# Decoder layer on 8 cores, feed-forward: edge columns made in the down stretch, a tile's last statistics behind the next tile's first pair, the last two runs' affine on VectorE

## The chip, the cores and the metric

The kernel runs on all 8 cores of one Trainium2 chip, as one program that every core executes on its own part of the tokens; the cores don't exchange data. Cores 0 to 3 are one die, cores 4 to 7 the other. The metric is device time in microseconds (us) of the slowest core. Five engines work beside one another: TensorE (PE, with its weight loads as PEld), VectorE (DVE), ScalarE (ACT), GpSimd (POOL) and SyncE (SP), which here issues the DMAs.

## The reference

One layer of a decoder: layer norm and modulation, a joint projection into gated linear attention and sliding-window attention, an output projection with a residual and a layer norm, then the feed-forward, which is the part that the change touches:

```python
x  = layer_norm_affine(ALPHA * x + gate1 * (y @ w_o), ln1_g, ln1_b)
h2 = layer_norm(x) * (1.0 + scale2) + shift2
u  = h2 @ w_up                                     # 1024 -> 2 x 2816
up = jnp.pad(u, ((0, 0), (CONV_W - 1, 0), (0, 0)))
u  = conv_b + sum(conv_w[t] * up[:, t:t + S] for t in range(CONV_W))   # CONV_W = 3, causal
u_gate, u_val = jnp.split(u, 2, axis=-1)
f  = gelu(u_gate) * u_val
x  = layer_norm_affine(ALPHA * x + gate2 * (f @ w_down), ln2_g, ln2_b)
```

The batch is 4 x 8192 tokens of 1024 values. The convolution reaches two tokens back, so the first two columns of a tile of tokens need the last two columns of the tile before.

## The kernel before

A core computes 4096 tokens. The program has three parts: a pre-pass over 31 subtiles of 128 tokens, the mixer over 33 subtiles (to about 1640 us), and the feed-forward over 8 tiles of 512 tokens. This text is about the feed-forward.

**Up stretch.** For each tile i, 22 pairs p (unit `fup`). A pair is two chunks of 128 channels, a gate chunk and a value chunk; chunk c is number 2p or 2p+1, c0 to c43. TensorE makes a chunk in 8 matmuls of 128x512 (L997) into one of four PSUM banks, taken in turn. ScalarE copies the chunk's last two columns to `halo` and makes the first tap of the convolution, `acc<-bank,cb,cw`. VectorE adds the two other taps, L1746 and L1749, and the second of them (event `v_acc`) frees the bank. GpSimd adds the edge terms to columns 0 and 1 (L1975). ScalarE then makes the gelu of the gate chunk, and GpSimd the product `fbuf<-acc,acc` (L1966), which frees two of the five `acc` buffers. The `acc` buffers are shared with the down stretch and go round in turn.

**Edge columns.** `edge_` (L1732 to L1737) makes `edge` for the next tile in four small VectorE instructions from `halo` and `cw`. ScalarE waits for it (event `v_edge`) ahead of its first instruction of a tile, because that instruction writes a `halo`; GpSimd waits for it ahead of its first edge addition.

**Down stretch.** Eight units `fdown` (g = 0 to 7), each 22 matmuls (L1009) into one of two other banks: run s = g // 2 of 128 tokens, half g % 2 of the 1024 outputs. VectorE multiplies by `gate2` (L1766, which frees the bank) and adds ALPHA times the residual, in place, in `xb` (L1770). There are two `xb` buffers. When both halves of a run are there, VectorE makes its statistics (`fvar`: two of L1418 and one L1423), GpSimd 1/sigma in three small instructions (L1826 to L1830), ScalarE the normalization (`fnorm`, one pass over 1024 columns), GpSimd the scale and the shift of the affine (`fg` L1987, `fb` L1992, 1024 columns each), and SyncE stores the run and, when the store has landed, loads the residual of two runs later into the same `xb`.

**What sets the order.** `ffn_order` writes one list of units by hand. Each engine walks the list and executes the units that it has, in order; only semaphores bind the engines to each other. Before the change the list runs, at the turn from tile i-1 to tile i: `fdown` 7, `fvar` of run 3, `fedge` of tile i, then `fup` 0, 1 with `fnorm` of run 3 behind it, `fup` 2 with `fg`, `fup` 3 with `fb`.

## Time and profile before

| | |
|---|---|
| median of 3 runs | 2614.7 us (2613.18 to 2625.93) |
| profiled execution, span of the slowest core (core 2) | 2613.3 us |
| spans of the other cores | 2603.5 to 2611.8 us |
| TensorE busy in that span | 2356.4 us (90%) |
| VectorE, ScalarE, GpSimd busy | 72%, 58%, 43% |
| feed-forward, from the first `fup` of tile 0 on | about 970 us |

The times of the profile are those of one execution, from its first to its last instruction on the slowest core. The profile gives no time for that execution beside its span; the span lies 1.4 us under the median of the runs. An engine can be busy nearly all the time and still not set the end: what counts is which wait ends last ahead of the engine that works through.

### The profile page before, as it was taken

The numbers are of one execution on the slowest core, as the hardware profiler recorded it, in microseconds if no ns is written. First come the engines' busy times: TensorE is split into PE (matmuls) and PEld (weight loads), VectorE is DVE, ScalarE is ACT, GpSimd is POOL, SyncE is SP. The second block draws the span as 40 slices with busy tenths as digits, with TensorE's granted clock in tenths as the row PEclk, the third lists the DMA queues.
The fourth block names the chain that finished last, engine by engine and source line by source line (L and its number), as shares of the span: only waits on it lengthen the run. The fifth ranks groups of instructions, "written<-read, shape, count | busy, mean of one in ns | idle before, by whom it ended". The sixth has DMA issues, their size and how long they took to land.

```text
span 2613.3 us, 50619 instructions; the slowest of 8 cores (2603.5 to 2613.3 us)
## 1 busy us (share of the span) xinstructions
PE 2356.4 (90%) x14231; PEld 1170.0 (45%) x14486; DVE 1876.9 (72%) x3832; ACT 1524.0 (58%) x3289; POOL 1128.2 (43%) x1542
## 2 busy tenths in 40 slices
PE   1788879999999999999999993799999999999997
PEld 1333444544454445445544543344444444444443
DVE  3567647777777777777777774678787878778785
ACT  1666646666666666666666663455464746455462
POOL 3122053444344445434443441355555554555554
PEclk9899989999999999999999995899999999999999
DMA  9997122443422122200000034411111020211101
GB/s 176 164 184 140 41 89 40 78 64 61 70 50 50 25 50 49 45 22 34 34 34 18 34 114 131 144 59 57 61 42 68 33 81 25 73 49 49 49 33 49
DMA packets 75538, 174.38 MB, mean 67 GB/s; under 512 B 7465, under 2 KB 44841, under 8 KB 74578
## 3 DMA queue, kind: packets, MB, share of 16 engines
q1 hardware_dynamic: 48274, 128.10, 14.7%
q0 software_dynamic: 26992, 43.03, 12.2%
q8 instruction: 125, 2.05, 0.3%
q14 instruction: 147, 1.20, 0.2%
HBM read 180.03 MB, written 51.40 MB: 89 GB/s over the span
## 4 chain that ended last, share of the span: by engine, by line
PE 60%; DVE 14%; ACT 11%; issue 9%; DMA 3%; POOL 2%; DVEq 1%; ACTq 0%; another core or an unknown queue 0%; POOLq 0%; SPq 0%
PE bank L997 21%; PE bank L803 15%; PE bank L1009 11%; ACT P L1030 2%; DVE mrow L1557 2%; DVE bank L1552 2%; DMA w_ga<-w_ada 2%; DVE ya L1633 2%; ACT sq L1030 2%; ACT L1030 2%; PE bank L906 1%; PE bank L824 1%; ACT hp L1030 1%; DVE stats L1418 1%; DVE PTc L1645 1%
## 5 line engine op out<-in xcount | busy, mean ns | idle before, releaser
L997 PE MATMUL bank<-h2T,w_up 128*128 128x512 bf16 x2759 | 611.9, 381 | 24.0 <-DVE acc L1749 14.8
L997 PEld LDWEIGHTS bank<-h2T,w_up 128*128 128x128 bf16 x2816 | 275.7, 98 | 358.3 <-issue 31.4
L1009 PE MATMUL bank<-w_down_sb,fbuf 128*128 128x512 bf16 x1376 | 305.0, 379 | 1.8
L1746 DVE SCALAR_TENSOR_TENSOR acc<-bank,cw,acc 128x511 f32<-128x511 f32 x352 | 261.6, 743 | 44.6 <-ACT acc L1030 36.3
L1030 ACT ACTIVATE acc<-bank,cb,cw 128x512 f32<-128x512 f32 x352 | 272.1, 778 | 32.4 <-POOL fbuf L1966 30.6
L1749 DVE SCALAR_TENSOR_TENSOR acc<-bank,cw,acc 128x510 f32<-128x510 f32 x352 | 263.5, 749 | 37.0 <-DVE acc L1746 0.5
L1966 POOL TENSOR_TENSOR fbuf<-acc,acc 128x512 bf16<-128x512 f32 x176 | 223.9, 1272 | 32.0 <-ACT acc L1030 27.5
L1826 POOL TENSOR_TENSOR rn<-mv,small 128x1 f32<-128x1 f32 x162 | 37.1, 229 | 464.6 <-DVE mv L1423 463.6
L1009 PEld LDWEIGHTS bank<-w_down_sb,fbuf 128*128 128x128 bf16 x1408 | 136.9, 98 | 161.5 <-issue 0.6
L1030 ACT ACTIVATE halo<-bank 128x2 f32<-128x2 f32 x352 | 60.2, 171 | 229.0 <-PE bank L997 166.9
L1552 DVE COPY_PREDICATED bank<-cst,bank 128x256 f32<-128x256 int32 x264 | 110.9, 420 | 111.4 <-PE bank L906 111.3
L1975 POOL TENSOR_TENSOR acc<-acc,edge 128x2 f32<-128x2 f32 x352 | 68.5, 195 | 234.8 <-DVE acc L1749 205.2
L1030 ACT ACTIVATE P<-bank,negm 128x128 bf16<-128x128 f32 x528 | 149.7, 367 | 33.7 <-DVE negm L1563 33.2
L1928 POOL TENSOR_TENSOR ybf<-ya,tb 128x1024 bf16<-128x1024 f32 x33 | 77.6, 2351 | 205.3 <-DVE tb L1670 186.9
L1557 DVE TENSOR_REDUCE mrow<-bank 128x2 f32<-128x256 f32 x264 | 112.3, 425 | 27.9 <-DVE bank L1552 0.9
L1030 ACT ACT_TABLE_LOAD x69 | 88.5, 1283 | 72.5 <-DVE negm L1563 64.1
L957 PE MATMUL bank<-w_o_sb,yT 128*128 128x512 bf16 x496 | 122.8, 385 | 7.5 <-DVE acc L1749 4.1
L1418 DVE BATCH_NORM_STATS2 stats<-xr 128x6 f32<-128x512 f32 x194 | 123.6, 679 | 8.1 <-DMA xr<-x_pre 7.7
L803 PE MATMUL bank<-w_v,hT 128*128 128x512 bf16 x511 | 126.6, 385 | 1.4 <-issue 0.6
L803 PE MATMUL bank<-w_r,hT 128*128 128x512 bf16 x512 | 123.7, 379 | 0.8
L803 PE MATMUL bank<-w_gb,hT 128*128 128x512 bf16 x511 | 120.9, 379 | 0.9
L1914 POOL TENSOR_SCALAR Tm<-U,ecol 128x256 bf16<-128x256 f32 x132 | 119.9, 920 | 1.6 <-ACT ecol L1030 1.4
(251 smaller groups left out, 4762.6 us busy)
## 6 DMA issues: line engine op xcount, KB each, us to landing
xr<-x_main SPq DMA_DIRECT2D x33, 512.0 KB, 4.8
s_x<-xr SPq DMA_DIRECT2D x33, 512.0 KB, 3.9
xa<-s_x SPq DMA_DIRECT2D x33, 512.0 KB, 3.4
xb<-s_x SPq DMA_DIRECT2D x32, 512.0 KB, 3.4
out<-xb SPq DMA_DIRECT2D x32, 512.0 KB, 2.6
xr<-x_pre SPq DMA_DIRECT2D x31, 512.0 KB, 8.6
s_up<-w_up POOLq DMA_DIRECT2D x8, 1408.0 KB, 16.8
w_up<-s_up SPq DMA_DIRECT2D x11, 1024.0 KB, 9.6
```

The source lines that it names most:

```text
L803: m = te.matmul(bk[:, 0:rhs.shape[2]], lhsT=hTs[s % 2][:, kc, :], rhs=rhs[:, kc, :], start=(kc == 0), stop=(kc == KC - 1))
L957: m = te.matmul(bk[:, :], lhsT=yT[:, kc, :], rhs=w_o[:, kc, j * 512:(j + 1) * 512], start=(kc == 0), stop=(kc == KC - 1))
L997: m = te.matmul(bk[:, :], lhsT=w_up[c // 4][:, kc, (c % 4) * 128:(c % 4 + 1) * 128], rhs=h2T[:, kc, :], start=(kc == 0), stop=(kc == KC - 1))
L1009: m = te.matmul(bk[:, :], lhsT=fbuf[:, kk, s * 128:(s + 1) * 128], rhs=w_down[:, kk, half * 512:(half + 1) * 512], start=(kk == 0), stop=( ...
L1030: ac.activation(out=out, in_=in_, func=func, **kw).then_inc(s.sem, s.up(*event))
L1418: m = ve.bn_stats(out=st_[:, par, half, :], in_=x[:, half * 512:(half + 1) * 512])
L1552: done(ve.copy_predicated(out=cur, mask=pmask.bitcast(I32).unsqueeze(1).to_broadcast([128, 2, 128]), data=prev), v_cp, t, u, g)
L1557: done(ve.tensor_reduce(out=mrow[:, 8 * g + 2 * u:8 * g + 2 * u + 2], in_=cur, axis=mybir.AxisListType.X, op=ALU.max), v_cp, t, u, g, "m")
L1746: done(ve.scalar_tensor_tensor(out=a[:, 1:512], in0=bk[:, 0:511], scalar=cw[:, 1, c:c + 1], in1=a[:, 1:512], op0=ALU.mult, op1=ALU.add), v ...
L1749: done(ve.scalar_tensor_tensor(out=a[:, 2:512], in0=bk[:, 0:510], scalar=cw[:, 0, c:c + 1], in1=a[:, 2:512], op0=ALU.mult, op1=ALU.add), v ...
L1914: m = po.tensor_scalar(out=Tm[:, h, :], in0=U[:, h, :], scalar1=ecol[:, h:h + 1], scalar2=None, op0=ALU.mult)
L1966: done(po.tensor_tensor(out=fbuf[:, p, :], in0=ag[:, :], in1=av[:, :], op=ALU.mult), g_f, i, p)
```

## The change

1. `fedge` of tile i+1 stands in the down stretch of tile i, behind `fdown` 1, instead of ahead of the first `fup` of tile i+1.
2. At the turn from one tile to the next, `fvar` of run 3 stands behind `fup` 0 of the next tile instead of behind `fdown` 7. `fnorm`, `fg` and `fb` of run 3 stand behind `fup` 2, 3 and 4 instead of 1, 2 and 3.
3. In the last tile, runs 2 and 3 have their affine on VectorE: `center` makes (x - mean) * g in two halves, `affine` makes that * (1/sigma) + b in two halves. ScalarE's `fnorm` and GpSimd's `fg` and `fb` are gone for these two runs. SyncE stores each half when it is there, so a run has two stores.
4. In the last tile, the statistics of run 3's first half (`fhalf`) stand ahead of `fdown` 7, and `fvar` makes only those of the second half.

```diff
     for i in range(NTILE):
         more = i + 1 < NTILE
-        out += [("fedge", i, 0)] if i else []
         for p in range(0 if i else 5, 22):
             out.append(("fup", i, p))
             if i:
-                out += {1: [("fnorm", i - 1, 3)], 2: [("fg", i - 1, 3)], 3: [("fb", i - 1, 3)]}.get(p, [])
+                out += {0: [("fvar", i - 1, 3)], 2: [("fnorm", i - 1, 3)], 3: [("fg", i - 1, 3)], 4: [("fb", i - 1, 3)]}.get(p, [])
...
         for g in range(8):
+            if g == 7 and not more:
+                out.append(("fhalf", i, 3))
             out.append(("fdown", i, g))
-            if g % 2:
+            if g % 2 and (g < 7 or not more):
                 out.append(("fvar", i, g // 2))
-            elif g:
+                if g >= 5 and not more:
+                    out += [("fcen", i, g // 2), ("faff", i, g // 2)]
+            elif g % 2 == 0 and g and (g < 6 or more):
                 out += [(name, i, g // 2 - 1) for name in ("fnorm", "fg", "fb")]
             if more:
-                out += {0: [("fst", i + 1, 2)], 1: [("fln", i + 1, 2)], 2: [("fst", i + 1, 3)], 3: [("fxT", i + 1, 2), ("fln", i + 1, 3)],
+                out += {0: [("fst", i + 1, 2)], 1: [("fln", i + 1, 2), ("fedge", i + 1, 0)], 2: [("fst", i + 1, 3)], 3: [("fxT", i + 1, 2), ("fln", i + 1, 3)],
                         5: [("fxT", i + 1, 3)]}.get(g, [])
-    return out + [(name, NTILE - 1, 3) for name in ("fnorm", "fg", "fb")]
+    return out
...
+                elif name == "faff":
+                    k = 4 * i + a
+                    for half in range(2):
+                        cs = slice(half * 512, half * 512 + 512)
+                        sy.wait_ge(v_aff.sem, v_aff.of(i, a, half))
+                        sy.dma_start(out=out_d[k * 128:(k + 1) * 128, cs], in_=xbs[k % 2][:, cs]).then_inc(
+                            d_out[k % 2].sem, d_out[k % 2].landed(*((i, a) if half else (i, a, "first"))))
...
+            def half_(i, s):
+
+                after(v_dn, i, 2 * s)
+                key = ("out", i, s)
+                done(ve.bn_stats(out=stats3[:, nidx3[key] % 2, 0, :], in_=xbs[(4 * i + s) % 2][:, 0:512]), v_stat, key, "first")
+
             def out(i, s):
                 after(v_dn, i, 2 * s + 1)
-                norm(("out", i, s), xbs[(4 * i + s) % 2], stats3, mv3, nidx3, norms3)
+                norm(("out", i, s), xbs[(4 * i + s) % 2], stats3, mv3, nidx3, norms3, (1,) if (i, s) == (NTILE - 1, 3) else (0, 1))
+
+            def center(i, s):
+                if s == 2:
+                    after(d_late, 2)
+                par = nidx3[("out", i, s)] % 4
+                after(v_stat, ("out", i, s))
+                for half in range(2):
+                    cs = slice(half * 512, half * 512 + 512)
+                    x = xbs[(4 * i + s) % 2][:, cs]
+                    done(ve.scalar_tensor_tensor(out=x, in0=x, scalar=mv3[:, par, 0:1], in1=ln3[:, 0, cs], op0=ALU.subtract, op1=ALU.mult), v_cen, i, s, half)
+
+            def affine(i, s):
+                par = nidx3[("out", i, s)] % 4
+                after(g_rstd, ("out", i, s), 1)
+                for half in range(2):
+                    cs = slice(half * 512, half * 512 + 512)
+                    x = xbs[(4 * i + s) % 2][:, cs]
+                    after(v_cen, i, s, half)
+                    done(ve.scalar_tensor_tensor(out=x, in0=x, scalar=rn3[:, par, 1:2], in1=ln3[:, 1, cs], op0=ALU.mult, op1=ALU.add), v_aff, i, s, half)
```

In the order of instructions (names as in the rows of the trace, with the number of the buffer): VectorE at the turn from tile 0 to tile 1, before.

```order
L1766 TENSOR_TENSOR acc_181<-bank,gate_186 128x512
L1770 SCALAR_TENSOR_TENSOR xb_176<-xb_176,acc_181 128x512
L1418 BN_STATS stats_194<-xb_176 128x6 x2
L1423 BN_AGGR mv_195<-stats_194 128x2
L1732 TENSOR_TENSOR edge<-halo_190,cw 128x44
L1733 TENSOR_TENSOR edge<-halo_190,cw 128x44
L1735 TENSOR_TENSOR edge<-edge 128x44
L1737 TENSOR_TENSOR edge<-halo_190,cw 128x44
L1746 SCALAR_TENSOR_TENSOR acc_182<-bank,cw,acc_182 128x511
L1749 SCALAR_TENSOR_TENSOR acc_182<-bank,cw,acc_182 128x510
L1746 SCALAR_TENSOR_TENSOR acc_183<-bank,cw,acc_183 128x511
L1749 SCALAR_TENSOR_TENSOR acc_183<-bank,cw,acc_183 128x510
```

The same place after the change. The two statistics rows now stand behind the two chunks of `fup` 0, and the four edge rows are gone from here.

```order
L1778 TENSOR_TENSOR acc_181<-bank,gate_186 128x512
L1782 SCALAR_TENSOR_TENSOR xb_176<-xb_176,acc_181 128x512
L1758 SCALAR_TENSOR_TENSOR acc_182<-bank,cw,acc_182 128x511
L1761 SCALAR_TENSOR_TENSOR acc_182<-bank,cw,acc_182 128x510
L1758 SCALAR_TENSOR_TENSOR acc_183<-bank,cw,acc_183 128x511
L1761 SCALAR_TENSOR_TENSOR acc_183<-bank,cw,acc_183 128x510
L1428 BN_STATS stats_194<-xb_176 128x6 x2
L1435 BN_AGGR mv_195<-stats_194 128x2
L1758 SCALAR_TENSOR_TENSOR acc_184<-bank,cw,acc_184 128x511
L1761 SCALAR_TENSOR_TENSOR acc_184<-bank,cw,acc_184 128x510
```

GpSimd in the up stretch of tile 1, before, from the product of pair 1 on.

```order
L1966 TENSOR_TENSOR fbuf<-acc_182,acc_183 128x512
L1975 TENSOR_TENSOR acc_180<-acc_180,edge 128x2
L1987 TENSOR_TENSOR xb_176<-xb_176,ln_199 128x1024
L1975 TENSOR_TENSOR acc_181<-acc_181,edge 128x2
L1966 TENSOR_TENSOR fbuf<-acc_184,acc_180 128x512
L1975 TENSOR_TENSOR acc_182<-acc_182,edge 128x2
L1992 TENSOR_TENSOR xb_176<-xb_176,ln_199 128x1024
L1975 TENSOR_TENSOR acc_183<-acc_183,edge 128x2
L1966 TENSOR_TENSOR fbuf<-acc_181,acc_182 128x512
L1975 TENSOR_TENSOR acc_184<-acc_184,edge 128x2
L1975 TENSOR_TENSOR acc_180<-acc_180,edge 128x2
L1966 TENSOR_TENSOR fbuf<-acc_183,acc_184 128x512
```

After, again from the product of pair 1 on. The scale (L1987, now L2024) and the shift (L1992, now L2029) of the last run each come two edge additions and one product later.

```order
L2003 TENSOR_TENSOR fbuf<-acc_182,acc_183 128x512
L2012 TENSOR_TENSOR acc_180<-acc_180,edge 128x2
L2012 TENSOR_TENSOR acc_181<-acc_181,edge 128x2
L2003 TENSOR_TENSOR fbuf<-acc_184,acc_180 128x512
L2012 TENSOR_TENSOR acc_182<-acc_182,edge 128x2
L2024 TENSOR_TENSOR xb_176<-xb_176,ln_199 128x1024
L2012 TENSOR_TENSOR acc_183<-acc_183,edge 128x2
L2003 TENSOR_TENSOR fbuf<-acc_181,acc_182 128x512
L2012 TENSOR_TENSOR acc_184<-acc_184,edge 128x2
L2029 TENSOR_TENSOR xb_176<-xb_176,ln_199 128x1024
L2012 TENSOR_TENSOR acc_180<-acc_180,edge 128x2
L2003 TENSOR_TENSOR fbuf<-acc_183,acc_184 128x512
```

VectorE in the last tile, before, from the first half of run 3 on; the program ends behind it.

```order
L1766 TENSOR_TENSOR acc_184<-bank,gate_186 128x512
L1770 SCALAR_TENSOR_TENSOR xb_176<-xb_176,acc_184 128x512
L1766 TENSOR_TENSOR acc_180<-bank,gate_186 128x512
L1770 SCALAR_TENSOR_TENSOR xb_176<-xb_176,acc_180 128x512
L1418 BN_STATS stats_194<-xb_176 128x6 x2
L1423 BN_AGGR mv_195<-stats_194 128x2
```

After: L1788 is the statistics of the first half, L1802 is `center` and L1811 is `affine`. They stand for what ScalarE and GpSimd did behind the end of VectorE's work.

```order
L1778 TENSOR_TENSOR acc_184<-bank,gate_186 128x512
L1782 SCALAR_TENSOR_TENSOR xb_176<-xb_176,acc_184 128x512
L1788 BN_STATS stats_194<-xb_176 128x6
L1778 TENSOR_TENSOR acc_180<-bank,gate_186 128x512
L1782 SCALAR_TENSOR_TENSOR xb_176<-xb_176,acc_180 128x512
L1428 BN_STATS stats_194<-xb_176 128x6
L1435 BN_AGGR mv_195<-stats_194 128x2
L1802 SCALAR_TENSOR_TENSOR xb_176<-xb_176,mv_195,ln_199 128x512 x2
L1811 SCALAR_TENSOR_TENSOR xb_176<-xb_176,rn_196,ln_199 128x512 x2
```

## Rows read from the trace of the kernel before

**Rows 1.** The page: busy time, share of the span and instructions of each engine.

```profile
PE 2356.4 (90%) x14231; PEld 1170.0 (45%) x14486; DVE 1876.9 (72%) x3832; ACT 1524.0 (58%) x3289; POOL 1128.2 (43%) x1542
```

**Rows 2.** The cores: span and mean granted TensorE clock.

```profile
core 1: 2611.8 us, clock 0.975
```

**Rows 3.** Waits, core 2, feed-forward: who for whom, total us, times, longest.

```profile
ACT halo L1030 <- DVE edge L1737: 60.6, 7, 9.6
...
PE bank L997 <- DVE acc L1749: 12.2, 7, 2.7
```

**Rows 4.** The same waits on core 1.

```profile
PE bank L997 <- DVE acc L1749: 11.1, 7, 1.7
```

**Rows 5.** Timeline, TensorE, core 2: start, duration, engine, line, tiles, count, [idle before].

```profile
1781.63 69.23 PE L997 MATMUL bank<-h2T,w_up 128*128 128x512 bf16 x314 [1.65 <-DVE acc L1749]
...
2252.69 70.91 PE L997 MATMUL bank<-h2T,w_up 128*128 128x512 bf16 x314 [2.71 <-DVE acc L1749]
```

**Rows 6.** Busy time by stretch, core 2, engines in order, PEclk before DMA share.

```profile
2240.00:2256.00 16.00, 13.24 (x55) 5.58 (x54) 10.88 (x18) 5.11 (x11) 6.35 (x9) 0.91 0.28 99
```

**Rows 7.** Timeline, all engines, core 2: tile 0's down stretch into tile 1's up.

```profile
1772.91 7.07 PE L997 MATMUL bank<-h2T,w_up 128*128 128x512 bf16 x31
...
1774.13 2.06 DVE L1770 SCALAR_TENSOR_TENSOR xb<-xb,acc 128x512 f32<-128x512 f32 x1
...
1776.30 1.29 DVE L1418 BATCH_NORM_STATS2 stats<-xb 128x6 f32<-128x512 f32 x2
...
1777.86 0.21 DVE L1732 TENSOR_TENSOR edge<-halo,cw 128x44 f32<-128x44 f32 x1
...
1778.89 0.17 ACT L1030 ACTIVATE halo<-bank 128x2 f32<-128x2 f32 x1 [8.50 <-DVE edge L1737]
...
1779.87 0.75 DVE L1746 SCALAR_TENSOR_TENSOR acc<-bank,cw,acc 128x511 f32<-128x511 f32 x1 [1.07 <-ACT acc L1030]
...
1780.73 0.75 DVE L1749 SCALAR_TENSOR_TENSOR acc<-bank,cw,acc 128x510 f32<-128x510 f32 x1
...
1797.07 0.78 ACT L1030 ACTIVATE acc<-bank,cb,cw 128x512 f32<-128x512 f32 x1 [1.21 <-POOL fbuf L1966]
...
1798.81 0.75 DVE L1749 SCALAR_TENSOR_TENSOR acc<-bank,cw,acc 128x510 f32<-128x510 f32 x1
```

**Rows 8.** Timeline, all engines, core 2: inside tile 0's down stretch.

```profile
1748.54 0.69 DVE L1766 TENSOR_TENSOR acc<-bank,gate 128x512 f32<-128x512 f32 x1 [1.55 <-PE bank L1009]
...
1749.34 0.69 DVE L1770 SCALAR_TENSOR_TENSOR xb<-xb,acc 128x512 f32<-128x512 f32 x1
...
1754.09 1.37 DVE L1770 SCALAR_TENSOR_TENSOR xb<-xb,acc 128x512 f32<-128x512 f32 x1
1754.87 0.64 POOL L1826 TENSOR_TENSOR rn<-mv,small 128x1 f32<-128x1 f32 x1
```

**Rows 9.** Timeline, all engines, core 2: the end of the program.

```profile
2596.14 1.88 DVE L1770 SCALAR_TENSOR_TENSOR xb<-xb,acc 128x512 f32<-128x512 f32 x1 [3.25 <-DMA xb<-s_x]
...
2597.94 0.68 DVE L1766 TENSOR_TENSOR acc<-bank,gate 128x512 f32<-128x512 f32 x1
2598.73 2.05 DVE L1770 SCALAR_TENSOR_TENSOR xb<-xb,acc 128x512 f32<-128x512 f32 x1
...
2600.88 1.29 DVE L1418 BATCH_NORM_STATS2 stats<-xb 128x6 f32<-128x512 f32 x2
2602.26 0.21 DVE L1423 BATCH_NORM_AGGREGATE mv<-stats 128x2 f32<-128x12 f32 x1
2602.68 0.19 POOL L1826 TENSOR_TENSOR rn<-mv,small 128x1 f32<-128x1 f32 x1 [2.46 <-DVE mv L1423]
2603.01 0.55 POOL L1828 TENSOR_TENSOR rn<-rn,small 128x1 f32<-128x1 f32 x1
...
2607.96 2.34 POOL L1992 TENSOR_TENSOR xb<-xb,ln 128x1024 f32<-128x1024 f32 x1
```

**Rows 10.** DMA issues in the last 53 us: count, KB each, median us to landing.

```profile
out<-xb SPq DMA_DIRECT2D x4, 512.0 KB, 2.6
```

More of the change, by code:

```diff
@@ L1412, in mod, with norm @@
                 done(ve.tensor_scalar(out=modcol[:, 1, :], in0=modcol[:, 1, :], scalar1=1.0, scalar2=None, op0=ALU.add), v_one, "col")
-            def norm(key, x, st_, mv_, index, keys):
+            def norm(key, x, st_, mv_, index, keys, halves=(0, 1)):
                 par, depth = index[key] % 2, mv_.shape[1]
-                for half in range(2):
+                for half in halves:
                     m = ve.bn_stats(out=st_[:, par, half, :], in_=x[:, half * 512:(half + 1) * 512])
@@ L1422, in norm @@
                 after(v_stat, key, "half")
+                if halves == (1,):
+                    after(v_stat, key, "first")
                 done(ve.bn_aggr(out=mv_[:, index[key] % depth, :], in_=st_[:, par, :, :].rearrange("p a b -> p (a b)")), v_stat, key)
@@ L1770, in down @@
                 done(ve.scalar_tensor_tensor(out=x, in0=x, scalar=float(ALPHA), in1=tmp[:, :], op0=ALU.mult, op1=ALU.add), v_dn, i, g)
+            def half_(i, s):
+                after(v_dn, i, 2 * s)
+                key = ("out", i, s)
+                done(ve.bn_stats(out=stats3[:, nidx3[key] % 2, 0, :], in_=xbs[(4 * i + s) % 2][:, 0:512]), v_stat, key, "first")
             def out(i, s):
                 after(v_dn, i, 2 * s + 1)
-                norm(("out", i, s), xbs[(4 * i + s) % 2], stats3, mv3, nidx3, norms3)
+                norm(("out", i, s), xbs[(4 * i + s) % 2], stats3, mv3, nidx3, norms3, (1,) if (i, s) == (NTILE - 1, 3) else (0, 1))
[16 more added lines that the diff above has]
+                    done(ve.scalar_tensor_tensor(out=x, in0=x, scalar=rn3[:, par, 1:2], in1=ln3[:, 1, cs], op0=ALU.mult, op1=ALU.add), v_aff, i, s, half)
             units = {"Gb": Gb_, "GT": GT_, "ln": ln, "xT": xT, "kv": kv, "z": z, "sc": sc, "A": A_, "U": U_, "qb": qb, "D": D_, "q": q, "k": k, "o": o_, "pt": pt, "pv": pv,
                      "ga": ga, "wo": wo, "ln1": ln1, "fmod": mod3_, "fst": ln3_, "fxT": xT3, "fhalo": halo_, "fedge": edge_, "fup": up,
-                     "fdown": down, "fvar": out}
+                     "fdown": down, "fhalf": half_, "fvar": out, "fcen": center, "faff": affine}
             for name, s, a in DVE_MIX:
```

4 lines of the change are left out of this document (2 added, 2 removed).

## The prediction, made before the changed kernel ran

> **What bounds the kernel now.** I read the page first, then the cores, the waits, TensorE's timeline, and last the timeline of all engines at two places. The page says that TensorE is busy for 90% of the span [rows 1]. So the question is where TensorE stands still, and what runs when it has ended. In the feed-forward TensorE's timeline has only one kind of gap: one per turn of a tile, seven in all, each put down to VectorE's second tap. The waits add them up to 12.2 us on core 2 and 11.1 us on core 1 [rows 3, 4]. Six of core 2's seven are 1.6 us and one is 2.71 us; behind that one TensorE took 70.91 us for the 40 chunks for which it took 69.23 us behind the others [rows 5]. The granted clock of the stretch around it is 0.91 [rows 6]: behind that wait TensorE ran for a while at the lower of its two levels, 1.2 instead of 2.4 GHz, and that cost 1.68 us. Behind the 1.6 us gaps it cost nothing. Core 2 is the profiled one, with 2613.3 us; core 1 has 2611.8 us [rows 2].
>
> Rows 7 show why TensorE waits. It starts tile 1's chunks at 1772.91, makes four in 7.07 us, and asks for its fifth bank at 1779.98 (its gap of 1.65 us ends at 1781.63 [rows 5]); from there a chunk takes 69.23 / 40 = 1.73 us. The bank comes when VectorE has ended c0's second tap, at 1780.73 + 0.75 = 1781.48. VectorE was free of the down stretch at 1774.13 + 2.06 = 1776.19; then it made statistics from 1776.30 and edge from 1777.86, ScalarE got on at 1778.89 after 8.50 us for edge, and the first tap could start at 1779.87 [rows 7]. ScalarE waits 60.6 us in seven places for edge [rows 3].
>
> **Part 1 and 2, the turn.** Without statistics and edge ahead of it, ScalarE can take c0 as soon as it is full: 1772.91 + 1.73 + about 0.4 (an estimate; even 1 us more changes nothing) = 1775.0, done by 1776. VectorE then is the later one, at 1776.2. The two taps take 0.86 + 0.75 us from the start of one to the end of the other [rows 7], and chunks follow each other every 1.51 us. So c0's bank is free at 1777.9, 2.1 us ahead of its need, and c1's at 1779.4, needed at 1781.7. Now come the statistics, 1.56 us (1776.30 to 1777.86 [rows 7]): c2's bank is free at 1782.6 instead of 1781.1, needed at 1783.4, 0.8 us ahead; c3's 1.0 us ahead. After that VectorE gains 0.2 us a chunk. The stall is gone, and what is late next has 0.8 us to spare.
>
> The second place to look at is the ring of five acc buffers, since GpSimd's scale and shift (2.3 us each [rows 9]) hold up the products that free them. Before, the shift made ScalarE wait 1.21 us for the product of pair 3, until 1797.07, and c11's bank came at 1798.81 + 0.75 = 1799.56 [rows 7]; TensorE asked for it, four chunks on, at 1781.63 + 11 x 1.73 = 1800.66, so 1.1 us were left. After the change, in us behind the tile's start: ScalarE's normalization, 1.2 us, stands at 12.8 to 14.0; c6's first tap is at 14.0 and its second ends at 16.5, wanted at 17.4. On GpSimd the product of pair 2 runs from 17.0 to 18.3, the scale to 20.8, the product of pair 3 to 22.1, the shift to 24.6, the product of pair 4 to 26.0. ScalarE can then make c13's first tap, 26.1 to 26.9, and VectorE's second ends at 28.6, wanted at 7.07 + 13 x 1.73 = 29.5. These are estimates, worked forward with the durations of the rows, good to some 0.3 us. So 0.6 to 0.9 us are left at both places: no stall, but little room.
>
> At the fifth turn the residual came late, and VectorE was free about 1.1 us later than at the others. There c2's bank would be 0.3 us late, so 0.3 to 0.4 us stay of 2.71 + 1.68.
>
> Edge itself now stands behind fdown 1. VectorE has 1.55 us of idle time there, up to 1748.54 [rows 8], and the four instructions take about 0.95 us (1777.86 to 1778.79). They are hidden by that wait for the next 4.8 us of matmuls; were the cover gone, the multiply that frees a bank would be 0.95 us later, and TensorE asks for that bank only a whole fdown later. SyncE's store of run 3 and the load behind it come one pair (3.5 us) later, and that residual is wanted in the down stretch some 60 us on: nothing.
>
> Sum for the turns: core 2, 12.2 + 1.7 - 0.4 = 13.5 us; core 1, which had no such fifth turn, 11.1 us.
>
> **Part 3 and 4, the end.** TensorE's last result reaches VectorE at 2597.94; then follow a multiply, an addition that takes 2.05 us, statistics from 2600.88, their aggregate at 2602.26, 1/sigma from 2602.68, ScalarE's pass, and GpSimd's two sweeps, the last from 2607.96 to 2610.30 [rows 9]. The store takes 2.6 us to land [rows 10], and with its issue the span is full. After the change, step by step on core 2's clock:
> - The addition takes 0.69 us, as at 1749.34 [rows 8], where GpSimd is not sweeping: it ends at 2599.42 instead of 2600.78. Run 2's sweeps, which lay beside it, are gone.
> - Half of the statistics is already made: 0.69 us, so the aggregate stands at 2600.3 to 2600.5.
> - center, two halves of 0.69 us (the same form of instruction, one column scalar and two inputs of 512 columns from SBUF): 2600.6 to 2602.0. Beside it GpSimd makes the first two of the 1/sigma instructions, which the aggregate starts 0.42 us after its own start and which end 0.33 + 0.55 us later (2602.26, 2602.68, 2603.01 [rows 9]): 2601.6.
> - affine, two halves: 2602.05 to 2603.4, if nothing stands against it.
>
> Something does. GpSimd's first 1/sigma instruction takes 0.19 us [rows 9], but 0.64 us where VectorE's addition with two inputs from SBUF ran beside it, and it ended with that one: 1754.87 + 0.64 against 1754.09 + 1.37 [rows 8]. center has two such inputs. Then each of the two GpSimd instructions waits for a half of center, the second ends at about 2602.8, and affine runs from 2602.9 to 2604.25. I take this, as the row shows the same pair of engines; the other end is 2603.4. The Trainium skill, in "SBUF — State Buffer", section "Who interferes with whom", says that such an instruction of VectorE and a reading one of GpSimd exclude each other for their whole length; by that rule the end is 2604.25, without it 2603.4, and the trace agrees with it (0.64 us against 0.19).
>
> Gain to the last store's issue: 2610.30 - 2604.25 = 6.05 us. Against it stands run 2's center and affine, 2.8 us and a wait for 1/sigma, now in VectorE's queue ahead of fdown 6. That queue has the wait for the residual to hide them: run 3's residual arrives at 2596.14 [rows 9]. By the same steps affine of run 2 ends at about 2595.9, the addition of fdown 6 at 2597.4 and fhalf at 2598.2, 0.25 us behind the 2597.94 at which the last multiply could start. 0 to 0.7 us, I take 0.25. The last store has half the bytes: at most 0.6 us sooner, and I take 0.1. The Trainium skill, "DMA: Bandwidth & Descriptors", on the two cost components, gives a fixed part of about 2.0 us and one by bytes; by it half a run saves 0.6 us, an estimate, while no row here has a store of 256 KB. Sum for the end: 5.9 us, from 5.2 to 7.4.
>
> **The sum.** Core 2: 2613.3 - 13.5 - 5.9 = 2593.9 us. Core 1: 2611.8 - 11.1 - 5.9 = 2594.8 us, now the slowest. Against the profiled span of 2613.3 that is -18.5 us (0.7%). The profile's span lies 1.4 us under the median of the runs, and I take the same difference for both: 2614.7 - 18.5 = 2596.2 us.
>
> **Rivals.**
> - The stall moves. Statistics at c2 or the late shift at c13 need more than the 0.6 to 0.9 us that I find, and TensorE waits about 1 us per tile there. For it: the room is no more than 0.9 us, and ScalarE already waits there 1.21 us for products [rows 7]. Against it: before the change the same scale and shift passed with 1.1 us left. 7 us less: 2603.
> - The end gains nothing: run 2's extra work on VectorE, the residual of run 3 and the exclusion above make the last multiply late, or half stores land late. For it: VectorE waits there for the residual, to 2596.14. Against it: 5.9 us would have to be lost in a chain of which I know each row. 2602.
> - Slower: the wait grows past 2.7 us at every turn, and each then draws the clock down as the fifth did: 2.71 + 1.68 = 4.4 us in place of 1.75. The place is c6 to c13, the point from which it decides is GpSimd's scale or shift holding a product 3.3 us longer than I find (2.7 plus the 0.6 in hand), more than a whole sweep. 7 x (4.4 - 1.75) - 5.9 = +12.7: 2627.
> - The change doesn't do what it says: the four edge instructions delay the bank of fdown 3, or ScalarE still waits at the turn. The event is then long past, and VectorE's idle time covers them; such a case would give about 2605 and stands in the moved stall's chance.
>
> **How the numbers follow.** Forecast 0.78, moved stall 0.12, no gain at the end 0.06, slower 0.04. The range goes down to 2591.5 (end without exclusion and with a sooner landing, 1.5 us; all of core 2's stalls on the slowest core, 2.4 us; rest for the runs' spread) and up to 2603.5, which takes in the two partial cases. A measurement of this kernel can tell about 0.5%, 13.1 us, from no change: 2601.6 divides faster from same. The partial cases, 2602 and 2603, lie just on the side of same. Faster 0.80, same 0.16, slower 0.04.
>
> **What would show it.** In the profile of the changed kernel TensorE's timeline from 1700 us on has no gap over 0.5 us at the turns, and no wait of ScalarE for edge; the wait of TensorE for the second tap falls from 12.2 us to under 1. Statistics stand between c1 and c3. At the end two additions of 0.7 us, center and affine of 0.69 us a half, 1/sigma stretched to about 2 us by center, and the last store issued about 7.5 us behind TensorE's last matmul, not 13.5. Wrong it would be made by a gap of a new kind at c6 to c17, by an addition of over 1 us at the end, or by a store that lands later than 2.6 us.

## The result, and the profile after

The changed kernel takes 0.9917 of the time of the kernel before (95% interval 0.9899 to 0.9935), which is 2593 us against the median of 2614.7 us, or 21.7 us less. The profiled execution took 2593.49 us, with a span of 2591.9 us on its slowest core, core 0. Executions in which one die ran at a lower granted clock are left out of the ratios in this text.

I forecast 2596.2 us, with a range from 2591.5 to 2603.5 us. The time lies in the range, on its fast side, and both terms of the sum turned out larger than I had them: the turns between the tiles and the end of the program.

The page, and the cores (columns as in [rows 1] and [rows 2]; after the change core 0 is the slowest, so its rows stand for those of core 2 before):

```profile
PE 2360.6 (91%) x14231; PEld 1170.5 (45%) x14486; DVE 1882.5 (73%) x3840; ACT 1524.8 (59%) x3287; POOL 1124.1 (43%) x1538
```

The span of the slowest core, with its mean granted clock (the other seven took from 2584.0 to 2591.4 us):

```profile
core 0: 2591.9 us, clock 0.973
```

The waits of the feed-forward on core 0 (who for whom, total us, times, longest), which answer to [rows 3]:

```profile
ACT halo L1040 <- PE bank L1007: 186.7, 255, 4.6
...
DVE xb L1782 <- DMA xb<-s_x: 25.7, 15, 2.5
...
PE bank L1007 <- DVE acc L1761: 0.2, 1, 0.2
```

The row of ScalarE waiting for edge is gone, and TensorE waits for the second tap in one place for 0.2 us, where it waited seven times for 12.2 us. That one place lies in tile 0, ahead of the first turn. ScalarE now waits for TensorE's banks, as it should where TensorE sets the pace. TensorE's timeline has no gap at all from 1706 us to its end.

The turn from tile 0 to tile 1 on VectorE, core 0 (start, duration, engine, line, tiles, count, [idle before]), which answers to [rows 7]:

```profile
1774.79 2.06 DVE L1782 SCALAR_TENSOR_TENSOR xb<-xb,acc 128x512 f32<-128x512 f32 x1
1776.77 0.74 DVE L1758 SCALAR_TENSOR_TENSOR acc<-bank,cw,acc 128x511 f32<-128x511 f32 x1
1777.62 0.75 DVE L1761 SCALAR_TENSOR_TENSOR acc<-bank,cw,acc 128x510 f32<-128x510 f32 x1
...
1779.13 0.75 DVE L1761 SCALAR_TENSOR_TENSOR acc<-bank,cw,acc 128x510 f32<-128x510 f32 x1
1779.79 1.27 DVE L1428 BATCH_NORM_STATS2 stats<-xb 128x6 f32<-128x512 f32 x2
...
1781.30 0.72 DVE L1758 SCALAR_TENSOR_TENSOR acc<-bank,cw,acc 128x511 f32<-128x511 f32 x1
```

VectorE comes out of the down stretch at 1774.79 + 2.06 = 1776.85 and is in the first tap at once. Two chunks, then the statistics from 1779.79 to the next tap at 1781.30, 1.5 us, then the chunks again.

The length of a tile is best read between the first `gate2` multiplications of two tiles. VectorE waits for TensorE there, so they give TensorE's pace, and no modelled end of a matmul is in them. Before, core 2, tiles 0 and 1:

```profile
1739.12 0.69 DVE L1766 TENSOR_TENSOR acc<-bank,gate 128x512 f32<-128x512 f32 x1 [1.13 <-PE bank L1009]
...
1856.60 0.69 DVE L1766 TENSOR_TENSOR acc<-bank,gate 128x512 f32<-128x512 f32 x1 [1.06 <-PE bank L1009]
```

After, core 0, tiles 6 and 7:

```profile
2434.17 0.69 DVE L1778 TENSOR_TENSOR acc<-bank,gate 128x512 f32<-128x512 f32 x1 [1.06 <-PE bank L1019]
...
2549.31 0.69 DVE L1778 TENSOR_TENSOR acc<-bank,gate 128x512 f32<-128x512 f32 x1 [2.48 <-PE bank L1019]
```

| from one tile's first down result to the next (us) | before, core 2 | before, core 1 | after, core 0 |
|---|---|---|---|
| tiles 0 to 4, each | 117.48 | 117.49 | 115.67 to 115.75 |
| tile 4 to 5 | 120.30 | 117.48 | 115.75 |
| tile 5 to 6 | 117.49 | 117.48 | 115.75 |
| tile 6 to 7 | 116.87 | 116.88 | 115.14 |
| sum of the seven | 824.6 | 821.8 | 809.6 |
| from the last tile's to the end of the span | 49.59 | 49.56 | 42.59 |
| first down result of tile 0, at | 1739.1 | 1740.4 | 1739.8 |

The spans are printed to 0.1 us, so times to the end of the span are good to 0.05 us, here and below. A turn lost 1.73 us before (117.48 against 115.75) and loses nothing now. The sum over the seven turns fell by 15.0 us where the fifth turn had been a bad one (core 2) and by 12.2 us where not (core 1). At the fifth turn VectorE comes out of the down stretch 1.1 us late on some cores, 4.3 us behind the tile's start instead of 3.2. After the change it did so on cores 1, 2, 4 and 5: their fifth tiles took 115.88 to 115.90 us, so at most 0.15 us is left of the loss. Core 0, in the table, was not late there. The end fell by 7.0 us. The spans of two cores also differ by when the feed-forward gets going: tile 0's first down result came anywhere from 1729.5 to 1740.4 us on the eight cores before, and from 1731.8 to 1739.8 us after, in a part of the program that is the same in both. From core 2 before to core 0 after: +0.6 - 15.0 - 7.0 = -21.4 us, the difference of the spans 2613.3 and 2591.9.

The end of the program, core 0, which answers to [rows 9]:

```profile
2577.83 1.42 DVE L1802 SCALAR_TENSOR_TENSOR xb<-xb,mv,ln 128x512 f32<-128x512 f32 x2
...
2579.82 1.42 DVE L1811 SCALAR_TENSOR_TENSOR xb<-xb,rn,ln 128x512 f32<-128x512 f32 x2 [0.58 <-POOL rn L1865]
...
2581.16 0.68 DVE L1778 TENSOR_TENSOR acc<-bank,gate 128x512 f32<-128x512 f32 x1
2581.95 0.69 DVE L1782 SCALAR_TENSOR_TENSOR xb<-xb,acc 128x512 f32<-128x512 f32 x1
2582.74 0.69 DVE L1788 BATCH_NORM_STATS2 stats<-xb 128x6 f32<-128x512 f32 x1
2583.36 0.67 DVE L1778 TENSOR_TENSOR acc<-bank,gate 128x512 f32<-128x512 f32 x1
2584.14 0.69 DVE L1782 SCALAR_TENSOR_TENSOR xb<-xb,acc 128x512 f32<-128x512 f32 x1
2584.94 0.69 DVE L1428 BATCH_NORM_STATS2 stats<-xb 128x6 f32<-128x512 f32 x1
2585.80 0.21 DVE L1435 BATCH_NORM_AGGREGATE mv<-stats 128x2 f32<-128x12 f32 x1 [0.17 <-DVE stats L1428]
2586.12 1.41 DVE L1802 SCALAR_TENSOR_TENSOR xb<-xb,mv,ln 128x512 f32<-128x512 f32 x2
2586.22 0.70 POOL L1863 TENSOR_TENSOR rn<-mv,small 128x1 f32<-128x1 f32 x1 [5.59 <-DVE mv L1435]
2587.07 0.88 POOL L1865 TENSOR_TENSOR rn<-rn,small 128x1 f32<-128x1 f32 x1
...
2588.12 1.42 DVE L1811 SCALAR_TENSOR_TENSOR xb<-xb,rn,ln 128x512 f32<-128x512 f32 x2 [0.58 <-POOL rn L1865]
```

The stores, their size and the median time to landing, against 2.6 us for 512 KB in [rows 10]:

```profile
out<-xb SPq DMA_DIRECT2D x2, 512.0 KB, 2.7
...
out<-xb SPq DMA_DIRECT2D x4, 256.0 KB, 2.0
```

### The profile page after: what moved, and what is told of

It reads as the page before. It is cut to its first block, busy times and chain, and to the rows that moved or that the text cites. A ratio compares the mean times of both kernels' runs of the same rounds, so it can differ in the third digit from the quotient of the medians.

```text
span 2591.9 us, 50630 instructions; the slowest of 8 cores (2584.0 to 2591.9 us)
## 1 busy us (share of the span) xinstructions
PE 2360.6 (91%) x14231; PEld 1170.5 (45%) x14486; DVE 1882.5 (73%) x3840; ACT 1524.8 (59%) x3287; POOL 1124.1 (43%) x1538
## 3 DMA queue, kind: packets, MB, share of 16 engines
q8 instruction: 125, 2.05, 0.3%
## 4 chain that ended last, share of the span: by engine, by line
PE 63%; DVE 12%; ACT 10%; issue 9%; DMA 3%; POOL 2%; DVEq 1%; ACTq 0%; SPq 0%; another core or an unknown queue 0%; POOLq 0%
PE bank L1007 22%; PE bank L813 15%; PE bank L1019 11%; ACT P L1040 2%; DVE mrow L1569 2%; DVE bank L1564 2%; DMA w_ga<-w_ada 2%; DVE ya L1645 2%; ACT sq L1040 2%; ACT L1040 2%; PE bank L736 1%; PE bank L834 1%; PE bank L916 1%; PE bank L754 1%; ACT hp L1040 1%
```

## The experiments

The theory: (a) at each turn VectorE's statistics (1.56 us) and edge (0.93 us), and ScalarE's first pass of 1.07 us that could only start behind edge, stood one behind another ahead of the first second tap, and TensorE ran out of its four banks; (b) at the end a chain of GpSimd and ScalarE passes behind VectorE was replaced by a shorter one on VectorE; the two add up. The rivals: the wait at the turn was only moved to another chunk or depends on one part alone; the end got shorter only because of the turns; GpSimd's instructions in the last run are slow by themselves; half stores bring nothing.

### Each part alone

`e_turn` has the new order at the turns and the old end:

```diff
-        out += [("fedge", i, 0)] if i else []
...
-                out += {1: [("fnorm", i - 1, 3)], 2: [("fg", i - 1, 3)], 3: [("fb", i - 1, 3)]}.get(p, [])
+                out += {0: [("fvar", i - 1, 3)], 2: [("fnorm", i - 1, 3)], 3: [("fg", i - 1, 3)], 4: [("fb", i - 1, 3)]}.get(p, [])
...
-                out.append(("fvar", i, g // 2))
+                if g < 7 or not more:
+                    out.append(("fvar", i, g // 2))
...
-                out += {0: [("fst", i + 1, 2)], 1: [("fln", i + 1, 2)], 2: [("fst", i + 1, 3)], 3: [("fxT", i + 1, 2), ("fln", i + 1, 3)],
+                out += {0: [("fst", i + 1, 2)], 1: [("fln", i + 1, 2), ("fedge", i + 1, 0)], 2: [("fst", i + 1, 3)], 3: [("fxT", i + 1, 2), ("fln", i + 1, 3)],
```

> Only the turn between tiles is changed (edge in the down stretch, statistics behind the first pair, normalization, scale and shift a pair later); the last tile ends as before. Theory (the two parts add up): tiles of 115.75 us instead of 117.48, as in the changed kernel, the fifth too, and 49.6 us from the last tile's first down result to the end; 12 to 15 us shorter, ratio about 0.9947. Rival (most of the gain comes from the end, the turns only move the wait): tiles stay above 117 us and the ratio above 0.997.

Measured: ratio 0.9939 (0.9918 to 0.9960). Tiles of 115.67 to 115.75 us on all cores, 115.75 to 115.91 us for the fifth, and 49.54 to 49.66 us at the end.

`e_tail` is the changed kernel with the old turns:

```diff
+        out += [("fedge", i, 0)] if i else []
...
-                out += {0: [("fvar", i - 1, 3)], 2: [("fnorm", i - 1, 3)], 3: [("fg", i - 1, 3)], 4: [("fb", i - 1, 3)]}.get(p, [])
+                out += {1: [("fnorm", i - 1, 3)], 2: [("fg", i - 1, 3)], 3: [("fb", i - 1, 3)]}.get(p, [])
...
-            if g % 2 and (g < 7 or not more):
+            if g % 2:
...
-                out += {0: [("fst", i + 1, 2)], 1: [("fln", i + 1, 2), ("fedge", i + 1, 0)], 2: [("fst", i + 1, 3)], 3: [("fxT", i + 1, 2), ("fln", i + 1, 3)],
+                out += {0: [("fst", i + 1, 2)], 1: [("fln", i + 1, 2)], 2: [("fst", i + 1, 3)], 3: [("fxT", i + 1, 2), ("fln", i + 1, 3)],
```

> Only the end of the last tile is changed (affine of runs 2 and 3 on VectorE in halves, half of the statistics ahead, two stores); the turns are as before. Theory: tiles of 117.48 us, and 42.65 us instead of 49.6 from the last tile's first down result to the end: 7 us shorter, ratio about 0.9973. Rival (the end only got shorter because the turns shifted the residual loads): more than 44 us there.

Measured: ratio 0.9968 (0.9955 to 0.9982). Tiles of 117.46 to 117.51 us, the fifth from 117.48 to 120.29 us (and on core 2 the sixth 117.67 us), and at the end 42.60 to 42.93 us on seven cores, 43.35 us on core 0, where the last store took 2.7 us to land instead of 2.1. So the end is shortened by itself. The two ratios multiplied give 0.9907, well inside the interval of the whole change. The interval of either part alone reaches past 0.995; that of the whole change doesn't.

This run also says something of the slow stretch behind the fifth turn. VectorE was late there on cores 0, 1, 3 and 6, and TensorE waited 2.69 to 2.71 us on all four, as on core 2 before. On cores 1 and 6 it then ran slow, with tiles of 120.02 and 120.29 us. On cores 0 and 3 it did not, with tiles of 118.61 us. Core 0:

```profile
2249.63 69.23 PE L1008 MATMUL bank<-h2T,w_up 128*128 128x512 bf16 x314 [2.71 <-DVE acc L1762]
```

The 40 chunks take 69.23 us, against 70.91 us behind the same wait in [rows 5]. The granted clock is 1.00 from 2250 to 2253 us here, and was 0.50 from 2253 to 2256 us on core 2 before. So such a wait can bring the clock down and doesn't always; what decides it stays open.

### Which part of the turn it is

`e_edge` moves edge alone; statistics, normalization, scale and shift stay where they were:

```diff
-        out += [("fedge", i, 0)] if i else []
...
-                out += {0: [("fst", i + 1, 2)], 1: [("fln", i + 1, 2)], 2: [("fst", i + 1, 3)], 3: [("fxT", i + 1, 2), ("fln", i + 1, 3)],
+                out += {0: [("fst", i + 1, 2)], 1: [("fln", i + 1, 2), ("fedge", i + 1, 0)], 2: [("fst", i + 1, 3)], 3: [("fxT", i + 1, 2), ("fln", i + 1, 3)],
```

> Of the turn only the edge columns are moved, statistics stay ahead of the next tile. Theory (edge costs twice: 0.93 us on VectorE, and ScalarE's first pass of 1.07 us comes only behind it): VectorE is free at 3.3 us behind the tile's start, statistics to 4.95, taps of the first chunk to 6.6, bank wanted at 6.9: no wait, tiles of 115.75 to 116.0 us; only the fifth, whose residual is late by 1.1 us, keeps 0.8 to 1.0 us. Rival (each part gives the share of its own time on VectorE): 0.8 us of the 1.73 us stay, tiles of 116.55 us.

Measured: 115.67 to 115.75 us for nearly all tiles of all cores. The fifth is 115.74 us on four cores and 116.52 to 116.57 us on the four others, and core 1 has one more of 116.54 us, its first. These are just the turns at which VectorE was 1.1 us late. TensorE's timeline of core 1 shows the two waits, and nearly no other:

```profile
1782.90 69.23 PE L996 MATMUL bank<-h2T,w_up 128*128 128x512 bf16 x320 [0.70 <-DVE acc L1748]
...
2246.81 69.23 PE L996 MATMUL bank<-h2T,w_up 128*128 128x512 bf16 x320 [0.63 <-DVE acc L1748]
```

So edge alone takes 1.73 us out of a turn, though VectorE spends 0.93 us on it. The rest was ScalarE's first pass, which no longer stands behind VectorE's work but runs beside it. On core 2 of this run:

```profile
1774.70 0.17 ACT L1029 ACTIVATE halo<-bank 128x2 f32<-128x2 f32 x1 [4.57 <-PE bank L996]
...
1777.55 0.73 DVE L1745 SCALAR_TENSOR_TENSOR acc<-bank,cw,acc 128x511 f32<-128x511 f32 x1
```

ScalarE starts while VectorE is still in the down stretch, and the first tap follows the statistics at once. The two items together, 0.93 + 1.07 = 2.0 us, are 0.3 us more than what a turn lost. So an ordinary turn loses nothing, and one that is 1.1 us late keeps 0.8.

`e_stats` moves the statistics (with normalization, scale and shift) and leaves edge at the turn:

```diff
-                out += {1: [("fnorm", i - 1, 3)], 2: [("fg", i - 1, 3)], 3: [("fb", i - 1, 3)]}.get(p, [])
+                out += {0: [("fvar", i - 1, 3)], 2: [("fnorm", i - 1, 3)], 3: [("fg", i - 1, 3)], 4: [("fb", i - 1, 3)]}.get(p, [])
...
-                out.append(("fvar", i, g // 2))
+                if g < 7 or not more:
+                    out.append(("fvar", i, g // 2))
```

> Of the turn only the statistics (and normalization, scale, shift) are moved, the edge columns stay ahead of the next tile. Theory: edge ends at 4.3 us behind the tile's start, ScalarE's first pass at 5.3, taps of the first chunk at 7.0 against 6.9, so 0.2 us of wait, and then the statistics push the third chunk to 11.6 us against 10.4: about 1.0 to 1.2 us of wait in all, tiles of 116.7 to 117.0 us, and TensorE's longer wait stands at the seventh chunk, not at the fifth. Rival (each part gives its own share): 0.2 us stay, tiles of 115.95 us.

Measured: 116.76 to 116.86 us a tile, 117.8 to 117.95 us for the fifth on seven of the eight cores (and 117.83 us for the fourth on core 7). The wait stands where the theory put it. TensorE and VectorE at the first turn of core 3:

```profile
1776.56 10.59 PE L998 MATMUL bank<-h2T,w_up 128*128 128x512 bf16 x48
...
1780.50 0.20 DVE L1738 TENSOR_TENSOR edge<-halo,cw 128x44 f32<-128x44 f32 x1
1780.80 0.17 ACT L1031 ACTIVATE halo<-bank 128x2 f32<-128x2 f32 x1 [6.75 <-DVE edge L1738]
...
1781.78 0.75 DVE L1747 SCALAR_TENSOR_TENSOR acc<-bank,cw,acc 128x511 f32<-128x511 f32 x1 [1.07 <-ACT acc L1031]
...
1784.82 1.28 DVE L1419 BATCH_NORM_STATS2 stats<-xb 128x6 f32<-128x512 f32 x2
...
1787.15 0.75 DVE L1750 SCALAR_TENSOR_TENSOR acc<-bank,cw,acc 128x510 f32<-128x510 f32 x1
...
1788.05 4.26 PE L998 MATMUL bank<-h2T,w_up 128*128 128x512 bf16 x19 [0.90 <-DVE acc L1750]
```

TensorE fills six chunks in 10.59 us and then waits 0.90 us for the second tap of 1787.15, that of the third chunk, which had the statistics ahead of it. Another 0.16 us of waiting lies inside the row, in its modelled end, as told further down; together they are the 1.0 us by which a tile is longer than 115.75. The 0.2 us that I expected at the fifth chunk come to less than 0.1. Moving 1.5 us of work by two chunks bought 0.7 us (117.48 to 116.8); moving 0.9 us of work out of the turn bought 1.73. What the statistics' move adds on top of edge's is only at the late turns, 0.65 us each (116.54 to 115.89). Both rivals by shares of VectorE's time fall with these two runs (they asked for 116.55 and 115.95 us).

### How much room is left at the ring of acc buffers

`e_pad2` and `e_pad4` put 2 and 4 more GpSimd additions, on a scratch tile, ahead of the shift of run 3:

```diff
             def shift(i, s):
+                if s == 3:
+                    for j in range(4):
+                        after(*((g_pad, i, j - 1) if j else (g_out, i, s, "g")))
+                        done(po.tensor_tensor(out=pad[:, :], in0=pad[:, :], in1=pad[:, :], op=ALU.add), g_pad, i, j)
                 x = xbs[(4 * i + s) % 2]
```

> The changed kernel with two more GpSimd additions of 128x176 (on a scratch tile, about 0.56 us each and 0.1 us between) ahead of the shift of run 3 in the next tile's up stretch. Theory (the ring of acc buffers had 1.1 us to spare at the chunk behind the shift): 1.3 us more leave a wait of about 0.2 us, tiles of 115.75 to 116.1 us. Rival (the ring is not near the path): tiles of 115.75 us.

> The same with four such additions, about 2.7 us. Theory: 1.1 us to spare are used up, TensorE waits 1.5 to 1.6 us in each tile for the second tap, some 17 chunks into the tile, tiles of 117.3 to 117.5 us. Rival (the ring is not near the path): 115.75 us.

Measured, tiles 0 to 5: 115.68 to 115.82 us with two, and 116.65 to 117.04 us with four. The exceptions are fifth tiles: with two, 116.84 us on core 1 and 115.98 us on core 7; with four, 118.03 us on core 1 and 117.12 us on core 3. On core 1, which was late at that turn in both runs, TensorE waits at chunks 6 and 17 (0.30 and 0.47 us with two). An addition took 0.48 us, not 0.56, and four took 2.36 us in a row, not 2.7, so my expectation for four was too high by that much. The place was right. TensorE's first wait on core 2 with four additions:

```profile
1803.97 46.78 PE L1009 MATMUL bank<-h2T,w_up 128*128 128x512 bf16 x216 [1.12 <-DVE acc L1763]
```

All engines of the same core just before it:

```profile
1795.20 2.36 POOL L2033 TENSOR_TENSOR pad<-pad 128x176 f32<-128x176 f32 x4
...
1797.52 2.36 POOL L2036 TENSOR_TENSOR xb<-xb,ln 128x1024 f32<-128x1024 f32 x1
...
1801.34 0.78 ACT L1042 ACTIVATE acc<-bank,cb,cw 128x512 f32<-128x512 f32 x1 [3.40 <-POOL fbuf L2006]
```

ScalarE waits 3.40 us for the product that the shift holds up, and TensorE 1.12 us at chunk 17: behind the wait it runs 46.78 us, which is 27 of the 44 chunks at 1.73 us. With 2.36 us added and 0.9 to 1.3 us lost, the room was 1.1 to 1.5 us; with about 1.1 us added, nearly nothing was lost at turns that weren't late, which says the same. It was estimated at 0.6 to 0.9 us in the prediction. So the place can hold half a GpSimd sweep more, not a whole one, and at a late turn not even the half without a loss. The rival, that the ring is not near the path, falls with the second run.

### The exclusion between VectorE and GpSimd

`e_cwait` lets center wait for 1/sigma, so that the two don't overlap:

```diff
                 par = nidx3[("out", i, s)] % 4
                 after(v_stat, ("out", i, s))
+                after(g_rstd, ("out", i, s), 1)
```

> The changed kernel, but center waits for 1/sigma, so that VectorE's instructions with two SBUF inputs and GpSimd's three small ones no longer lie beside one another. Theory (they exclude each other): GpSimd's first two take 0.19 and 0.55 us again instead of 0.70 and 0.88, 1/sigma is there 0.5 to 0.8 us sooner, and as center now starts 1.0 us later the last run ends 0.45 us later; with run 2 the same once more, 43.5 us from the last tile's first down result to the end instead of 42.65. Rival (GpSimd is slow there of itself, as its data have just been written): 0.70 and 0.88 us stay, and the end is 1.0 us or more later for each run.

Measured: 43.5 us from the last tile's first down result to the end, on all eight cores. The last run on core 2:

```profile
2589.97 0.21 DVE L1435 BATCH_NORM_AGGREGATE mv<-stats 128x2 f32<-128x12 f32 x1 [0.17 <-DVE stats L1428]
2590.39 0.19 POOL L1864 TENSOR_TENSOR rn<-mv,small 128x1 f32<-128x1 f32 x1 [6.85 <-DVE mv L1435]
2590.72 0.55 POOL L1866 TENSOR_TENSOR rn<-rn,small 128x1 f32<-128x1 f32 x1
2591.38 1.42 DVE L1803 SCALAR_TENSOR_TENSOR xb<-xb,mv,ln 128x512 f32<-128x512 f32 x2 [1.21 <-POOL rn L1866]
2591.44 0.83 POOL L1868 TENSOR_SCALAR rn<-mv,rn 128x1 f32<-128x1 f32 x1 [0.17 <-POOL rn L1866]
2592.72 1.40 DVE L1812 SCALAR_TENSOR_TENSOR xb<-xb,rn,ln 128x512 f32<-128x512 f32 x2
```

GpSimd's first two instructions are back at 0.19 and 0.55 us, and the third, which now lies beside center, takes 0.83 us where it took 0.27 beside nothing. Whichever of the three lies beside a VectorE instruction with two inputs from SBUF is stretched, so it is the overlap and not the instruction that makes it slow. The overlap is still the better choice, 42.6 against 43.5 us: 1/sigma comes later by it, but center is done by then.

### Two stores, or one

`e_store1` stores each of the last two runs whole, when its second half is there:

```diff
-                    for half in range(2):
-                        cs = slice(half * 512, half * 512 + 512)
-                        sy.wait_ge(v_aff.sem, v_aff.of(i, a, half))
-                        sy.dma_start(out=out_d[k * 128:(k + 1) * 128, cs], in_=xbs[k % 2][:, cs]).then_inc(
-                            d_out[k % 2].sem, d_out[k % 2].landed(*((i, a) if half else (i, a, "first"))))
+                    sy.wait_ge(v_aff.sem, v_aff.of(i, a, 1))
+                    sy.dma_start(out=out_d[k * 128:(k + 1) * 128, :], in_=xbs[k % 2][:, :]).then_inc(d_out[k % 2].sem, d_out[k % 2].landed(i, a))
```

> The changed kernel with one store of 512 KB a run instead of two halves, issued when the second half is there. Theory (half the bytes land 0.6 us sooner, 2.0 against 2.6 us): 43.25 us from the last tile's first down result to the end instead of 42.65. Rival (the landing is a fixed time and the first half's store hides nothing): 42.65 us.

Measured: 43.2 us on all eight cores, and the stores take 2.6 us to land again. The half that is issued early hides its own time, and the last half lands 0.6 us sooner.

### A version that fills the wait for 1/sigma

In the changed kernel VectorE waits 0.58 us for 1/sigma in each of the last two runs, and its queue holds the last multiply behind TensorE's last result. `e_late` puts the second half of run 2's affine between run 3's center and affine:

```diff
-                    out += [("fcen", i, g // 2), ("faff", i, g // 2)]
+                    out += [("fcen", i, g // 2)] + ([("flate", i, 2)] if g == 7 else []) + [("faff", i, g // 2)]
...
-                for half in range(2):
+                for half in halves or ((0,) if s == 2 else (0, 1)):
...
-                     "fdown": down, "fhalf": half_, "fvar": out, "fcen": center, "faff": affine}
+                     "fdown": down, "fhalf": half_, "fvar": out, "fcen": center, "faff": affine, "flate": lambda i, s: affine(i, s, (1,))}
```

> The changed kernel, but the second half of run 2's affine stands between run 3's center and affine, where VectorE waited 0.58 us for 1/sigma. Theory (VectorE's own queue held the last multiply 0.8 us behind TensorE's last result): the last multiply starts 0.3 to 0.45 us sooner, now bound by run 3's residual, and the half hides in the wait, so 42.3 us instead of 42.65 from the last tile's first down result to the end, if GpSimd's second 1/sigma instruction, which has waited since the middle of center, gets the port ahead of VectorE's next instruction. Rival (VectorE's queued instruction gets the port first): that instruction takes 0.7 us more, the half is not hidden, and the end stays at 42.65 to 43.0. Against the kernel before both expect a ratio of about 0.992.

Measured: 42.35 us from the last tile's first down result to the end on core 3, the slowest, and from 42.37 to 42.77 us on the other seven, against 42.59 to 42.68 us. So the gain is 0.3 us at best, 0.14 us on the mean of the cores, and on core 2 it is a loss of 0.1 us. That is far below what a ratio could tell; only the trace shows it. Core 3:

```profile
2582.07 0.69 DVE L1782 SCALAR_TENSOR_TENSOR xb<-xb,acc 128x512 f32<-128x512 f32 x1 [0.43 <-DMA xb<-s_x]
...
2583.47 0.67 DVE L1778 TENSOR_TENSOR acc<-bank,gate 128x512 f32<-128x512 f32 x1
...
2587.19 0.88 POOL L1865 TENSOR_TENSOR rn<-rn,small 128x1 f32<-128x1 f32 x1
2587.58 2.08 DVE L1811 SCALAR_TENSOR_TENSOR xb<-xb,rn,ln 128x512 f32<-128x512 f32 x3
```

VectorE does three halves in a row from 2587.58, without a wait for 1/sigma, and GpSimd's second instruction still takes 0.88 us: VectorE's next instruction, ready in the queue, doesn't push it back further, nor is it held itself (2.08 us for three halves). This part went the same way on all eight cores. What sets the last multiply now is the residual of run 3, for which VectorE waits 0.43 us at 2582.07. On core 2 that residual came later:

```profile
2579.92 0.69 DVE L1782 SCALAR_TENSOR_TENSOR xb<-xb,acc 128x512 f32<-128x512 f32 x1 [0.90 <-DMA xb<-s_x]
```

Across the eight cores the time to the end goes with this wait, from 0.43 us and 42.35 us to 0.90 us and 42.77 us. The gain was as large as expected only where the residual came early.

## Why the prediction was right, and where it was off

- **What bounds the kernel: right.** The seven waits of TensorE for the second tap were lost time, and taking away what stands ahead of it took them all away.
- **The size of a turn: too small.** I took the idle time in the row, 1.57 us, and added the slow stretch only at the fifth turn. A turn had cost 1.73 us. The row of four chunks ahead of the wait gives 7.07 us [rows 7]. After the change the 44 chunks of a tile stand in one unbroken row of 76.14 us, so a chunk takes (76.14 - 7.07) / 40 = 1.727 us and four take 6.9 us. The rest of the row is the last matmul's modelled end, so 0.16 us of each wait lay inside the busy time. Seven times 0.16 is 1.1 us, and core 1's turns gave 12.2 where I had 11.1. The rival "slower" priced the same turn at 1.75 us, which was nearer than the sum.
- **The fifth turn: its cost was 4.55 us** (120.30 - 115.75) where I had 2.71 + 1.68 = 4.4, by the same 0.16 us. What stays of it is at most 0.15 us where VectorE was late and nothing where not; I had 0.3 to 0.4. The 1.68 us of slow stretch in it were no fixed price of the wait: in `e_tail` two cores had the same wait without them. The rival "slower", which let every such wait draw the clock down, was dearer than the runs bear out.
- **VectorE and the banks behind the turn: right.** Statistics stand behind the second chunk and cost no wait.
- **The ring of acc buffers: right in place and sign, with more room than I found,** 1.1 to 1.5 us against 0.6 to 0.9, by the two runs with added work.
- **Edge hidden in the down stretch: right,** but the prediction took the two moves together and did not see that they are unequal: edge does the work, the statistics' move only covers the turns whose residual comes late.
- **The end, from the last multiply's start to the last affine half: right.** I had 2597.94 to 2604.25, 6.3 us; measured 2583.36 to 2589.54, 6.2 us. The exclusion is there, the two instructions taking 0.70 and 0.88 us. By the rule of the Trainium skill, "SBUF — State Buffer", "Who interferes with whom", a VectorE instruction with two SBUF inputs and a GpSimd instruction that reads SBUF contend for one shared pair of ports, which is an exclusive lock. The trace agrees for GpSimd. It doesn't for VectorE, whose own halves were not lengthened (1.42 us for two beside GpSimd, 1.40 us without, in `e_cwait`); there the measurement decides.
- **Run 2's work ahead of the last multiply: the sign was wrong.** I compared with 2597.94 as if TensorE had set it. It had not. The multiplications come every 4.75 us where they wait for TensorE. The last that did, before on core 2 and after on core 0:

```profile
2582.70 0.69 DVE L1766 TENSOR_TENSOR acc<-bank,gate 128x512 f32<-128x512 f32 x1 [0.95 <-PE bank L1009]
```

```profile
2568.31 0.69 DVE L1778 TENSOR_TENSOR acc<-bank,gate 128x512 f32<-128x512 f32 x1 [0.96 <-PE bank L1019]
```

So before, the last result was there at 2582.70 + 3 x 4.75 = 2596.95, and the late residual, with an addition of 1.88 us behind it, had held the multiply 1.0 us [rows 9]. Now run 2's affine holds it 0.8 us (2583.36 against 2568.31 + 3 x 4.75 = 2582.56). So this term is +0.2 us of gain, not -0.25.
- **Landing: at the far end of what I allowed.** I took 0.1 us of a possible 0.6, and it is 0.6 us: 2.0 us against 2.6. The estimate by the two cost components of the Trainium skill, "DMA: Bandwidth & Descriptors", had 0.6 us, and the trace agrees with this difference. It doesn't agree with the fixed part of about 2.0 us: with it half a run would land in 2.6 us, and the whole landing took 2.0.
- **The slowest core: a matter of the start.** I let core 1 be the slowest, 2594.8 us; it was core 0, with 2591.9. Of these 2.9 us, 0.6 is the start, 1.1 the turns and 1.1 the end. Each core's span is what its start gives plus the same feed-forward, and the start differs by up to 11 us from core to core and moves from one execution to the next, in a part that isn't changed. That is more than all that was off in the sum (1.1 us for the turns, 0.3 for the fifth, 0.45 for the last multiply, 0.5 for the landing). So that the time came this close rests in part on luck: had another start been the latest, the same errors could have added up to more or been covered.
- **The rivals.** No wait was moved, the end did gain, and no turn went slower. ScalarE's longest wait for a product is 1.4 us.

## What to carry to other kernels

Where an engine at full pace loses a little at each turn of a loop, look for the chain behind it that crosses engines: one small item ahead of another engine's first step costs its own time and that of the step. Move that item first, and into idle time that another wait gives; moving a longer item by a few positions only helps if the buffers behind it have the room, which is to be worked out chunk by chunk. At the end of a program, when no other work hides anything, two passes on the engine that has the data beat three passes on two others, and a last store in halves saved 0.6 us of landing here.

The time of a stall is read from the distance between two equal events of two iterations, not from the idle time in a row; and a start time in a trace says when the operation began, not when its input was there.
